# Convolution taps of 1,024 columns, q, k and v kept in token order, and identity transposes at the start of a two-layer encoder

**Trace summary.** How to read it: one execution, slowest core, us unless ns; L and a number is a source line. 1 busy time by engine, 2 the same in 40 slices (tenths; PEclk the granted TensorE clock), 3 DMA queues, 4 the chain that set the end, 5 groups by cost and what they waited for, 6 DMA issues and landing times.

```text
span 914.6 us, 12223 instructions; the slowest of 8 cores (894.7 to 914.6 us)
## 1 busy us (share of the span) xinstructions
PE 870.1 (95%) x4572; PEld 736.9 (81%) x4572; DVE 565.2 (62%) x1075; ACT 342.0 (37%) x671; POOL 412.6 (45%) x281
## 2 busy tenths in 40 slices
PE   6989999999999998999999999998999989899897
PEld 5868888888888887999877888886888978788675
DVE  4579999999942886778621265325556565654432
ACT  4632012131324235888533223213334354734241
POOL 0043022041204445888836776432212873495871
PEclk9878888888999999999899999999899999999999
DMA  8821104252455253787665597645332542235341
GB/s 242 269 92 56 38 25 137 73 150 77 124 161 167 72 196 109 239 253 217 186 209 188 175 284 226 190 150 151 126 120 102 146 135 77 71 93 184 95 145 52
DMA packets 63188, 132.67 MB, mean 145 GB/s; under 512 B 10713, under 2 KB 23641, under 8 KB 63001
## 3 DMA queue, kind: packets, MB, share of 16 engines
q1 hardware_dynamic: 62553, 130.18, 47.1%
q0 software_dynamic: 576, 1.70, 0.8%
HBM read 97.98 MB, written 32.31 MB: 142 GB/s over the span
## 4 chain that ended last, share of the span: by engine, by line
PE 65%; DMA 10%; POOL 7%; DVE 6%; ACT 4%; SPq 4%; issue 4%; ACTq 0%; DVEq 0%; POOLq 0%
PE ie_ps L240 17%; PE ie_ps L243 15%; PE od_ps L2336 8%; PE gt_ps L1738 8%; PE op_ps L1476 3%; DMA w_raw<-wall 3%; DMA op_orl<-o_half 2%; PE gt_ps_kv L1774 2%; PE gt_ps_p L1754 2%; PE na_ps_pv L1049 2%; DMA na_v_raw<-v_by_window 1%; DMA ie_x<-x 1%; PE od_ps L2346 1%; POOL w_lo_part L173 1%; DMA w_lo_part<-q_parts 1%
## 5 line engine op out<-in xcount | busy, mean ns | idle before, releaser
L187 POOL TENSOR_TENSOR w_lo_part<-w_raw,w_hi_part 128x1024 fp32r<-128x1024 f32 x36 | 86.0, 2396 | 194.9 <-ACT w_hi_part L180 194.7
L644 DVE SCALAR_TENSOR_TENSOR ie_ps<-ie_u,ie_wconv,ie_ps 128x512 f32<-128x512 f32 x240 | 161.0, 769 | 0.0
L171 POOL TENSOR_TENSOR w_hi_part<-w_raw,zero 128x1024 fp32r<-128x1024 f32 x36 | 69.8, 1939 | 59.4 <-PE od_ps L2336 37.9
L240 PE MATMUL ie_ps<-rows_hi,w_hi_part 128*128 128x512 f32 x224 | 95.1, 424 | 0.0
L240 PE MATMUL ie_ps<-rows_lo,w_hi_part 128*128 128x512 f32 x224 | 94.8, 423 | 0.0
L240 PE MATMUL ie_ps<-rows_hi,w_lo_part 128*128 128x512 f32 x224 | 94.7, 423 | 0.0
L173 POOL TENSOR_TENSOR w_lo_part<-w_raw,w_hi_part 128x1024 fp32r<-128x1024 f32 x36 | 89.9, 2498 | 2.8
L243 PE MATMUL ie_ps<-w_hi_part,rows_hi 128*128 128x512 f32 x192 | 78.3, 408 | 0.0
L243 PE MATMUL ie_ps<-w_hi_part,rows_lo 128*128 128x512 f32 x192 | 77.6, 404 | 0.0
L243 PE MATMUL ie_ps<-w_lo_part,rows_hi 128*128 128x512 f32 x192 | 77.5, 404 | 0.0
L180 ACT CAST w_hi_part<-w_raw 128x1024 fp32r<-128x1024 f32 x40 | 41.8, 1050 | 82.7 <-DMA w_raw<-wall 70.5
(11 more groups left out here) (322 smaller groups left out, 2208.6 us busy)
## 6 DMA issues: line engine op xcount, KB each, us to landing
w_raw<-wall SPq DMA_DIRECT2D x72, 512.0 KB, 4.3
w_flat<-x_fm SPq DMA_DIRECT2D x16, 256.0 KB, 10.9
ie_x<-x SPq DMA_DIRECT2D x8, 512.0 KB, 12.8
w_hi_part<-k_parts SPq DMA_DIRECT2D x8, 512.0 KB, 8.9
w_hi_part<-q_parts SPq DMA_DIRECT2D x8, 512.0 KB, 9.1
op_in<-x SPq DMA_DIRECT2D x8, 512.0 KB, 5.4
x<-op_in SPq DMA_DIRECT2D x8, 512.0 KB, 3.9
gt_x<-x SPq DMA_DIRECT2D x16, 256.0 KB, 4.6
```

The source lines that it names most:

```text
L171: pool.tensor_tensor(hi, raw, g.zero[:, 0:1].broadcast_to([P, QCOLS]), ALU.add).then_inc(g.w_hi, 1)
L187: pool.tensor_tensor(g.W[1][:, slot, off:off + QCOLS], g.raw[:, n % 2, :], g.W[0][:, slot, off:off + QCOLS].bitcast(F32), ALU.subtract).th ...
L240: mm = pe.matmul(psum[:, bank(u)], w_at(g, name, a, k * HALF + c * P, P), g.XT[m][:, k, b * 512:(b + 1) * 512], start=i == 0, stop=i == 3 ...
L644: dve.scalar_tensor_tensor(out, ubuf[:, cc, at.start + s:at.stop + s], wconv[:, cc, s:s + 1], out, ALU.mult, ALU.add).then_inc(taps, 1)
```

**Old kernel.**

- median of three runs: 914.04 us
- the three runs: 913.83, 914.04, 934.87 us
- the profiled execution, its time: 916.38 us
- its span on the slowest core (core 3): 914.6 us
- spans of cores 0 to 3: 904.3, 899.4, 903.5, 914.6 us
- spans of cores 4 to 7: 901.6, 902.5, 894.7, 904.3 us
- median granted TensorE clock, die of cores 0 to 3: 0.954
- the same, die of cores 4 to 7: 0.983
- busy share on core 3: TensorE, VectorE, GpSimd, ScalarE: 95%, 62%, 45%, 37%

**Task.**

```python
h = rmsnorm(x, g_pre)
q, k, v, g_a, u_a, u_b, g_b = split(h @ w_in_e)          # seven groups of 512 columns
a_out = neighbourhood_attention(q, k, v, rpb) * silu(g_a) # 8 heads, tokens on a grid of 16 x 64,
                                                          # window 8 rows x 16 columns
u = u_a * sigmoid(u_b)
u = depthwise_conv(u, dw_w) + dw_b                        # 31 taps along the tokens, 512 channels
u = silu(layernorm(u)) * silu(g_b)
o = concat([a_out, u]) @ w_out_e
```

**Patch.**

1. Each convolution step is one instruction of 1,024 columns over two adjoining banks, and the steps are spread over units 5 to 43 by a plan of room, in place of up to four a unit from the unit where their input is ready.
2. q, k and v stay in token order. TensorE reads the tokens of q in the order of the query tiles (runs of 16) and has its own copy `ie_rq` of the row scales in that order; the evictions of q and k are single contiguous instructions. Keys are read by TensorE in runs of 32. Loads of v are made by block (16 issues for 4), stores of the attention output by quarter (8 for 2), stores of v are one for two.
3. The identity is loaded first of all, and TensorE transposes it 16 times before its first matmul.
4. ScalarE splits weights before it copies the second row scales, and TensorE spreads those before unit 7 in place of unit 6.

```diff
+def by_query_tile(ap):
+    return ap.rearrange("p (r m c) -> p m r c", m=4, r=8)
...
-                    mm = pe.matmul(psum[:, bank(u)], w_at(g, name, a, k * HALF + c * P, P),
-                                   g.XT[m][:, k, b * 512:(b + 1) * 512], start=i == 0, stop=i == 3 * KC - 1)
+                    tokens, out = g.XT[m][:, k, b * 512:(b + 1) * 512], psum[:, bank(u)]
+                    if name == "q":
+                        tokens, out = by_query_tile(tokens), out.rearrange("p (m r c) -> p m r c", m=4, r=8)
+                    mm = pe.matmul(out, w_at(g, name, a, k * HALF + c * P, P), tokens, start=i == 0, stop=i == 3 * KC - 1)
...
-    ps_c = [banks[:, 5], banks[:, 6]]
-    conv_at = [slice(0, 512), slice(512, TOK)]
+    ps_c = banks[:, 5:7].rearrange("p a c -> p (a c)")
...
-    tap_plan = [[] for _ in kinds]
-    cc, s, rest = 0, 0, 0
-    for u, kd in enumerate(kinds):
-        for _ in range(4):
-            if cc < 4 and u + 1 >= CONV_IN[cc] and u >= rest:
-                tap_plan[u].append((cc, s))
-                s += 1
-                if s > TAPS:
-                    cc, s, rest = cc + 1, 0, u + 1
+    FIRST_TAP, LAST_TAP = 5, Y0 - 3
+    STEPS = 4 * (TAPS + 1)
+    beside = {"tanh_u": 1, "u": 2, "copy": 2, "v": 0, "gate": 1}
+    room = [16 - 2 * beside[kd] if FIRST_TAP <= u <= LAST_TAP else 0 for u, kd in enumerate(kinds)]
+    tap_plan, done = [], 0
+    for u in range(U):
+        due = -(-STEPS * sum(room[:u + 1]) // sum(room))
+        tap_plan.append([(n // (TAPS + 1), n % (TAPS + 1)) for n in range(done, due)])
+        done = due
...
+        sp.dma_start(g.ident[:], g.c_ident).then_inc(ident_in, 16)
         for k in range(KC):
...
-        sp.dma_start(g.ident[:], g.c_ident).then_inc(ident_in, 16)
...
-            for i in range(2):
-                at, out = conv_at[i], ps_c[i]
-                if base:
-                    dve.wait_ge(taps, base + i - 1)
...
+                dve.scalar_tensor_tensor(ps_c, ubuf[:, cc, s:TOK + s], wconv[:, cc, s:s + 1], ps_c, ALU.mult, ALU.add).then_inc(taps, 1)
...
-            early = [x for x in steps[:2] if steps[0][1]] if kd == "u" else steps if kd == "copy" else []
+            early = steps[:1] if kd == "copy" else []
...
-            if u == 6:
+            if u == 7:
                 spread_rows(1)
...
+        pe.wait_ge(ident_in, 16)
+        for _ in range(16):
+            pe.transpose(ps[:, 2, 0:P], g.ident[:], g.ident[:])
         first_units()
...
+def keys_of(K, b, cb):
+    return K.rearrange("p (r c) -> p r c", c=GRID)[:, 4 * b:4 * (b + NA_K), W0[cb]:W0[cb] + 32]
+def values_of(g, w, b, cols):
+    return g.v.rearrange("(b r c) d -> b r c d", b=NBLK, r=4)[b, :, W0[w]:W0[w] + 32, cols]
...
                 for w in range(4):
-                    sp.dma_start(vraw[:, NBLK * w:NBLK * (w + 1), cols],
-                                 g.v.rearrange("c r b d -> (c r) b d")[4 * W0[w]:4 * W0[w] + P, :, hp * P:(hp + 1) * P][:, :, cols]).then_inc(v_in, 16)
+                    for b in range(NBLK):
+                        sp.dma_start(vraw[:, NBLK * w + b, first:P],
+                                     values_of(g, w, b, slice(hp * P + first, (hp + 1) * P))).then_inc(v_in, 16)
...
                 for b in range(NB):
-                    sp.dma_start(g.attn.rearrange("(b r m c) d -> b c r m d", b=NB, r=8, m=4)[b, :, :, :, hp * P:(hp + 1) * P],
-                                 out[:, hp % 2, 4 * b:4 * b + 4]).then_inc(attn_out[hp % 2], 16)
+                    for m in range(4):
+                        sp.dma_start(g.attn.rearrange("(b r m c) d -> b m r c d", b=NB, r=8, m=4)[b, m, :, :, hp * P:(hp + 1) * P],
+                                     out[:, hp % 2, 4 * b + m]).then_inc(attn_out[hp % 2], 16)
```

More of the change, by code:

```diff
@@ L98, in dram @@
         self.k = d("k_parts", 2, HALF, TOK)
-        self.v = d("v_by_window", GRID, 4, NBLK, HALF)
+        self.v = d("values", TOK, HALF)
         self.gate_a = d("gate_a", TOK, HALF)
@@ L278, in in_even @@
     ones = rscale.sb("ie_ones", [P, P], F32R)
+    Rq = g.region(OP_ROWS + 16384 + 4096).sb("ie_rq", [P, NB, HALF])
     first_raw = lambda k: g.raw[:, k // 2, k % 2 * HALF:(k % 2 + 1) * HALF] if k < 4 else g.early[:, (k - 4) * HALF:(k - 3) * HALF]
@@ L300, in in_even @@
     cln_in, conv_t = g.sem("ie_cln_in"), g.sem("ie_conv_t")
-    CONVOLVED = 2 * 4 * (TAPS + 1)
+    CONVOLVED = 4 * (TAPS + 1)
     stats, pooled, yrow, y_tanhed, urow, cln_ready, mixed = [
@@ L330, in in_even @@
     CONV_IN = [6, 8, 12, 16]
-    tap_plan = [[] for _ in kinds]
-    cc, s, rest = 0, 0, 0
-    for u, kd in enumerate(kinds):
-        for _ in range(4):
-            if cc < 4 and u + 1 >= CONV_IN[cc] and u >= rest:
-                tap_plan[u].append((cc, s))
-                s += 1
-                if s > TAPS:
-                    cc, s, rest = cc + 1, 0, u + 1
+    FIRST_TAP, LAST_TAP = 5, Y0 - 3
[7 more added lines that the diff above has]
+        done = due
     def hi_out(s, u):
-        return sum(32 if kinds[v] == "v" else 16 for v in range(u) if hi_slot[v] is not None and hi_slot[v] % 4 == s)
+        return sum(16 for v in range(u) if hi_slot[v] is not None and hi_slot[v] % 4 == s)
     def lo_out(s, u):
@@ L368, in dest @@
         return tiles_of(g.gate_a if n == "ga" else g.gate_b, j)
[L370 to L382, removed]
     @g.block("in_even").sync
@@ L422, in _ @@
                 sp.wait_ge(ev_act, by_act[u + 1])
-                for i in range(2):
-                    sp.dma_start(g.v[:, 2 * j % 4 + i, j // 2, :],
-                                 stage_hi[i * GRID:(i + 1) * GRID, hi_slot[u] % 4].bitcast(F32)).then_inc(hi_stored[hi_slot[u] % 4], 16)
+                sp.dma_start(tiles_of(g.v, j), stage_hi[:, hi_slot[u] % 4].bitcast(F32)).then_inc(hi_stored[hi_slot[u] % 4], 16)
             if u == Y0 - 4:
@@ L508, in spread_r @@
             act.copy(R[:, b], ps_n[:, b]).then_inc(rows_r, 1)
+            if b:
+                act.wait_ge(rows_r, 2)
         for k in range(KC):
@@ L519, in _ @@
             if u == 4:
-                spread_r(1)
[L521 to L527, removed]
+                act.wait_ge(h_lo, NB * KC)
+            if i >= 1 and j == 1:
+                act.wait_ge(mm_done, UPN * i)
+            for q in ({4: (0, 1), 5: (2,), 6: (3,)} if i == 0 else {1: (0,), 2: (1,), 3: (2,), 4: (3,)}).get(j, ()):
+                if i + 1 < len(names):
+                    high_quarter(g, act, QBASE[i + 1] + q)
+            if u == 4:
+                spread_r(1)
+            if u == UPN:
+                for b in range(NB):
+                    act.copy(Rq[:, b].rearrange("p (m r c) -> p m r c", m=4, r=8), by_query_tile(R[:, b])).then_inc(rows_r, 1)
             if kd == "u":
@@ L558, in _ @@
                     act.wait_ge(scaling, 5)
-                act.activation(by_tile(n, dst), from_rows(n, ps[:, bank(u)]), ACT.Copy,
+                act.activation(dst, ps[:, bank(u)], ACT.Copy,
                                scale=half_r[:, j:j + 1] if kd == "v" else SCALE[n]).then_inc(ev_act, 1)
@@ L593, in scaled @@
             dve.wait_ge(mm_done, u + 1)
-            dve.tensor_tensor(ps[:, bank(u)], ps[:, bank(u)], R[:, block_of(u)], ALU.mult).then_inc(rescaled, 1)
+            if u == 2 * UPN:
+                dve.wait_ge(rows_r, 4)
+            factor = Rq if names[u // UPN] == "q" else R
+            dve.tensor_tensor(ps[:, bank(u)], ps[:, bank(u)], factor[:, block_of(u)], ALU.mult).then_inc(rescaled, 1)
         for k in range(KC):
@@ L630, in conv_step @@
         def conv_step(cc, s):
-            base = 2 * ((TAPS + 1) * cc + s)
+            base = (TAPS + 1) * cc + s
             if s == 0:
@@ L636, in conv_step @@
                     dve.wait_ge(padded, len(PADS))
-            for i in range(2):
-                at, out = conv_at[i], ps_c[i]
-                if base:
-                    dve.wait_ge(taps, base + i - 1)
[L641 to L647, removed]
+            if base:
+                dve.wait_ge(taps, base)
+            if s == 0:
+                dve.tensor_scalar(ps_c, ubuf[:, cc, 0:TOK], wconv[:, cc, 0:1], None, ALU.mult).then_inc(taps, 1)
+            elif s < TAPS:
+                dve.scalar_tensor_tensor(ps_c, ubuf[:, cc, s:TOK + s], wconv[:, cc, s:s + 1], ps_c, ALU.mult, ALU.add).then_inc(taps, 1)
+            else:
+                dve.tensor_scalar(ubuf[:, cc, 0:TOK], ps_c, 0.5, wconv[:, cc, TAPS:TAPS + 1], ALU.mult, ALU.add).then_inc(taps, 1)
         def low_unit(u):
@@ L654, in low_unit @@
                 dve.wait_ge(stored[sl], 16 * (slot[u] // 4))
[L655 to L660, removed]
+            dve.scalar_tensor_tensor(stage[:, sl], ps[:, bank(u)], SCALE[n], stage_hi[:, hi_slot[u] % 4].bitcast(F32),
+                                     ALU.mult, ALU.subtract).then_inc(ev_dve, 1)
         def finish(t):
@@ L786 @@
 NA_K = 3
+V_IN = 16 * 4 * NBLK
+OUT_DONE = 16 * 4 * NB
 class EvenHeads:
@@ L818, in products @@
             pe.wait_ge(self.qk_in, 16 * 3)
```

(41 more changed lines are left out.)

**After the run.** The edit cost 2.2% of the run time.

The changed kernel is slower: 934.38 us median of four runs (933.41 to 939.48) against 913.93 us (913.46 to 934.87), a ratio of 1.0223 with a 95% interval of 1.0194 to 1.0253. So it is slower, and whether by more than 2% stays open. The profiled execution took 933.41 us, and its span on the slowest core, core 5, is 931.6 us.

What follows compares the result with a forecast made beforehand. The prediction took TensorE on the last-ending cores, at clock 0.81, to bound the in-projection. Costs of 5 us against gains of 4 made about nothing; a one-in-four chance of regained clock leaned it 4 us down: 910 us, between 886 and 922.

Steps and rivals of the forecast that it cites:

- The loads of v: Attention stage: 16 issues instead of 4 put 6.5 us of queue ahead of loads of q and k; 3 us counted.
- A wait of TensorE costs only its own length: Attention stage: an unstated assumption, with exposed waits priced by their length alone and no size given for a lower clock afterwards.
- The slowest cores gain 2 us in the in-projection: In-projection: core 3, at clock 0.81, gets only what it loses to taps once its clock is back, some 2 us.
- a lighter VectorE or another start: In-projection: may return die 0's clock before 220 us, about 20 to 25 us over the whole stretch; chance one in four.
- A tap of 1,024 columns takes 1.3 us in place of 1.54: In-projection convolution: wide taps save about 30 us of VectorE; cores 4 to 7 can turn two thirds into time.
- Warm matmuls at the start: Kernel start: worth 1 to 2 us at most, since row scales come from loads that don't become faster.
- the last store: End of attention stage: 8 issues instead of 2 cost some 3.3 us at most; 2 us counted.
- The strongest way to slower: Attention stage: all issues of v exposed at three head pairs and at the stores, 20 us more, 934 us.

**Why the prediction was wrong.**

The main cause of the measured outcome is the load of v. In token order its source is 4 groups of 32 rows, in 16 issues, and a load of one pair of heads moves at about 80 GB/s with a fifth to a third of the DMA engines busy: 4.5 packets of 512 bytes are under way at a time, against 10.1 from evenly spaced rows. It stands in a closed loop with GpSimd's split over one buffer. The period of that loop, one turn for two heads, grew from 22.9 to 30.4 us, and the attention stage, from the end of the in-projection to the last attention output, grew from 95.8 to 125.8 us. With the same 16 issues from evenly spaced rows the stage was 106.6 us and the kernel took 1.0025 times the kernel before, with 4 issues for each load of v from such rows 103.0 us and 0.9933 times, and with the stores in 2 issues as well 96.9 us and 0.9916 times. So of the 30.0 us of stage the shape of the source is worth 19.2 us, two thirds. The other 10.8 us are 3.6 for the number of issues, 6.1 for the stores and 1.1 that are left, when they are undone in this order. The split among them depends on the order: 16 issues of the old shape put into the kernel before cost 10.7 us by themselves, and the stores put back alone, with the slow loads kept, gave nothing back (125.2 us, 1.0222 times). The whole kernel lost less than its attention stage, since the in-projection became faster: on the slowest core 24.2 us were lost in the one and 7.9 us won in the other.

- *The loads of v: 6.5 us more in the queue for each, ahead of loads of q and k, 3 us of it exposed.* The prediction priced 12 more issues at 0.54 us each and let most of that hide behind TensorE. This is the step that failed, in three ways. The victim was wrong: not q and k behind v, but v itself, for which GpSimd waited 40.6 us instead of 14.5. The mechanism was wrong: extra issue time was charged once per load against TensorE's slack, where it had to be added to a loop (13.8 us of splits and table, 12 us of issues, 4.5 us of landing) that is compared with TensorE's 23 us for two heads. At some 23 us before, the loop had nearly no slack. And a term was missing: the new shape of the source was not priced at all, only the count at the old 0.54 us an issue. On core 2 a full load took 2.7 to 3.9 us of issues before, 8.5 to 9.0 us with 16 issues of the old shape, some 5 us more and near the 6.5, but 11.7 to 12.6 us with 16 of the new one. The shape is the larger part: the kernel before with 16 issues of the old shape took only 1.0108 times its time. The term of 3 us stands against 30.0 us of stage.
- *A wait of TensorE costs only its own length.* The prediction took this for granted. TensorE also came back at the lower clock: 0.50 granted after 7.33 us without work, the same matmuls 0.64 us apart instead of 0.33. How much of the 30 us that is was not isolated.
- *The slowest cores gain 2 us in the in-projection, since their clock is at 0.81, and only the others gain from the taps.* That the cores whose granted clock is 0.81 of full speed gain nothing from the convolution was right: the kernel before with only the wide taps and their new plan moved the end of the in-projection from 339.6 to 328.4 us on a full-clock core and left cores at 0.81 at 350 us, time ratio 0.9987. The size for the whole change was off: its slow-clock cores ended at 340.3 to 343.4 us instead of 348.4 to 351.8. Of these 8 us some 6 come from 160 to 220 us, where their clock was 0.95 and not 0.81 (256 matmuls instead of 230), and 2 to 3 from the start: from 40 to 60 us these cores issued 72 to 77 matmuls instead of 59 to 63. What brought the clock back is open; with wide taps alone it came back on two cores of six. The prediction gave a lighter VectorE or another start one chance in four of doing it; that it happened in the profiled run shows neither as its cause.
- *A tap of 1,024 columns takes 1.3 us in place of 1.54, about 30 us less in all, of which a full-clock core turns two thirds into time.* The length was right, 1.286 us. The saving was not: the 1.54 us adds up the records of two narrow taps, which overlap. In a row they take 1.34 us a step, and VectorE was busy with taps for 154.3 us instead of 161.0, 6.7 us less. Full-clock cores still ended the in-projection 11 us earlier with the wide taps and their plan alone. So 4 us and more of that gain have another source, which the prediction did not price: the plan moves steps out of the stretch in which VectorE was full. That is argued from the busy times, no run has the plan alone.
- *Warm matmuls at the start are worth 1 to 2 us at most, and the last store 2 us.* The first was not isolated from the other edits at the start, the identity loaded first and the order of splitting and spreading. Together they are worth the 2 to 3 us named above, as the kernel with the wide taps alone has none of them and its slow-clock cores issue 57 to 65 matmuls from 40 to 60 us. The second was about right: from the start of the last output to the landed store 7.2 us instead of 4.9.
- *The strongest way to slower, 934 us, all issues of v exposed.* Its time is that of the result, and this is in part luck: with all 16 issues of the old shape the kernel before took some 10 us more, half of the 20 us; the rest came from the shape, and some 8 us that the in-projection won were not in it.

**What to carry to other kernels.**

A change of data order in HBM is priced at each transfer that reads it: how many issues, and what the outermost dimension of the source now is, since here 4 groups of 32 rows moved at 78 GB/s where 128 evenly spaced rows moved at 141 and 172. A load that waits for its single buffer to be consumed is part of a loop; add up issue, landing and consumption and compare the sum with the period of the engine that must stay busy, instead of asking what waits behind the load. Before a saving is read from the mean length of an instruction, its count times that mean is compared with the busy time: where the product is larger, as 184.6 us against 161.0 here, the records overlap. Where cores run at different granted clocks, a saving on another engine counts only on the cores whose clock isn't the limit.

**What was not expected of the hardware.**

- Issues of DMAs with the grouped source are longer themselves: 16 of them take 8.9 to 9.1 us for the first pair of heads, of which a load moves half the bytes, and 11.5 to 13.5 us for later ones; with the plain source in the changed kernel it is 7.5 to 7.6 and 7.4 to 9.2 us.
- TensorE reads tokens of q in runs of 16 more slowly at full clock. Windows of the changed kernel's core 3 in the units of q, then of core 4 of the kernel with wide taps alone:

```profile
120.00:130.00 10.00, 10.00 (x43) 7.91 (x42) 9.93 (x12) 2.52 (x4) 4.79 (x2) 1.00 0.69 229
130.00:140.00 10.00, 10.00 (x44) 7.91 (x43) 9.25 (x10) 1.98 (x3) 2.40 (x1) 1.00 0.23 86
```

```profile
120.00:130.00 10.00, 10.00 (x46) 8.29 (x45) 9.52 (x16) 3.72 (x5) 4.17 (x2) 1.00 0.65 166
130.00:140.00 10.00, 10.00 (x46) 8.29 (x45) 9.81 (x15) 2.85 (x3) 3.06 (x2) 1.00 0.45 150
```

From the start of the first to the start of the last, the 192 matmuls of q take 45.72 us on this core and 43.29 us on that one, 239 ns each instead of 227, or 2.4 us in all; the 192 matmuls of v behind them, whose reads are unchanged, take 227 ns in both. (A row of a window also counts the matmuls that reach into it, so its count divided into 10 us gives too little.) At 0.81 nothing of it is seen: the matmuls of q take 50.15 us on core 0 in both kernels.
